# State-space groups: the last dense steps of the next group go around the norm

## The chip, the cores and the metric

The kernel runs on one core of one Trainium2 chip. The metric is the device time of one execution in microseconds (us). Engines in the text: TensorE (PE in the rows; PEld is its weight load), VectorE (DVE), ScalarE (ACT), GpSimd (POOL), and SyncE (SP), which here issues most DMAs.

## The reference

The reference is one inference step of a hybrid decoder on 1024 prompt tokens and 8 sample tokens, 1032 in all: gated DeltaNet heads, a Mamba-2 state-space mixer, cross-attention to a memory and an MLP. The change lies in the state-space mixer, cut here to what matters:

```python
xs_, Bm, Cm = split_cols(silu(causal_dwconv(xbc) + ssm_conv_b), ...)
y_b, ssm_S_new = ssd_chunked(xs_, dt, A, Bm, Cm, state)      # y = C.B * L @ (x dt) + C @ S, chunk after chunk
y_b = (y_b + ssm_D[:, None] * xs_) * silu(z)
y_b = rmsnorm(y_b by group, ssm_norm_w)                      # 8 groups of 256 columns
```

## The kernel before

**The stage.** The state-space mixer is worked through in eight groups (g = 0 to 7; the first and the last written out, 1 to 6 a loop). Each group has 128 columns of B, 128 of C, 256 of x and 256 of z: six weight tiles of 1024 x 128, which are projected from the input on TensorE. The projections of group g + 1 are interleaved with the rest of group g, by hand: `fill(step)` stands at fixed places in PE's program and issues the number of dense steps that `SFILL` gives for that place.

**Dense steps, parts, tiles.** A dense step (function `bcxz`, `project_parts`) is three matmuls of 128 x 128 against 128 x 344 tokens (high times high, high times low, low times high). Eight steps make a part: one weight tile on a third of the tokens, collected in one PSUM bank (0, 1 or 2), and copied out by ScalarE (L1869 for x, B, C, L1872 for z). Three parts make a tile, six tiles (18 parts, 144 steps) a group. A part may start when the part three before it has been copied.

**The order on PE in a group** (function `body`, L1327 to L1408): transposes of the last raw rows (`rw`, L1338), fill; transposes of B (`tb`, L1343), fill; transposes of x (`tx`, L1348), fill; small transposes (L1353) and C·B (`cb`, L1356), fill; the scan's chunks c = 0 to 7 (L1363 state update, L1371 and L1375 outputs, L1382 transposes of z), a fill behind each; the final state (`fs`, L1386), fill; broadcasts for the sample tokens (L1392); fill("norm"); the norm's matmul (`n8`, L1399), which waits for VectorE's squares (`y8sq_ready`); the transposes of the scaled y (`to0` to `to3`, L1406), each of which waits for two of ScalarE's eight scaled chunks (`ys_ready`, L2017).

**The order on ScalarE.** Each `evac(step)` copies the parts that end in that fill. Behind the norm: n8's square root, the eight scalings (L2017), the parts of "norm", tanh of the next z twice (L1886), then in the next group the copy of rw (L1584, `move`), the parts of "rw", the copies of tb, `decays(g, 0)`, and so on. `high_weights` copies a loaded weight slab to its high part (L1618); its place between the fills is fixed. In the scan:

```python
for c in range(NC):
    evac(f"scan{c}")
    if more and c in (0, 2, 5):
        high_weights((6 * g, W_SSM + (9, 10, 11)[c // 2]))
    if c == 2:
        decays(g, 3)
```

`decays(g, q)` (L1904, L1908) makes the decay factors of the chunks 2q and 2q + 1, for which VectorE waits in `weights(q)` (L2614). VectorE calls weights(0), (1), (2) ahead of the scan and weights(3) behind chunk 3, and has convolution steps of the next group between the chunks.

**The order on SP.** One queue, with waits in order. A slab is loaded when PE has finished the tile two before it:

```python
def load_slab(base, it, k, src):
    wait(sp, proj_full, 3 * it + 3 * (base + k - 1))
    ...
    sp.dma_start(slabv[k % 2], src).then_inc(slab_loaded[k % 2], 16)
```

In a group the queue holds: `row_stores(g)` (six small stores, L774 and L775, which wait for ScalarE's copy of rw), `stores(g - 1)` (the sample states, L783, and the previous group's y, L791 and L794), the slabs of tiles 2, 3, 4 and 5 of group g + 1 and 0 and 1 of group g + 2 (L622), and loads of decay rows (L759) and states (L798) between them. VectorE waits for the stores of y (`yb_stored`) before it writes yt again at L2600, and L2600 gives back the banks that C·B needs.

GpSimd makes the low parts of the weights (L2999) and scales the sample states (L3069).

Of the kernel before, what the change touches and what calls it, by code (L numbers as in the profile page):

```python
# [14 lines left out]
def wait(eng, sem, value):  # L15

    if isinstance(value, int) and value <= 0:
        return
    eng.wait_ge(sem, value)
# [64 lines left out]
def hybrid_step(nc, io):  # L84
# [11 lines left out]
    NC = T // P  # L96
# [28 lines left out]
    with ExitStack() as ctx:  # L125
# [395 lines left out]
            snames += [(f"su{c}", 5 + c % 2), (f"y{c}", 3 + c % 2)] + ([(f"tz{c // 2}", 7)] if c % 2 else [])  # L521
        snames += [("fs", 7), "bb0", "bb1", "cc0", "cc1", "n8", "to0", "to1", "to2", "to3"]
        ssm_plan = Banks(gdn_plan.next_base(GH_N), snames)
        SFILL = {"rw": 8, "tb": 8, "tx": 16, "cb": 24, "scan": 8, "fs": 8, "decode": 0, "norm": 16}
        SSTEPS = ["rw", "tb", "tx", "cb"] + [f"scan{c}" for c in range(NC)] + ["fs", "decode", "norm"]

        def sfills(step):
            n = lambda s: SFILL[s.rstrip("0123456789")]
            i = SSTEPS.index(step)
            return sum(n(s) for s in SSTEPS[:i]), sum(n(s) for s in SSTEPS[:i + 1])  # L530

# [4 lines left out]
        def kfills(step):  # L536

            i = KSTEPS.index(step)
            return sum(KFILL.get(s, 8) for s in KSTEPS[:i]), sum(KFILL.get(s, 8) for s in KSTEPS[:i + 1])
# [425 lines left out]
        def _(pe):  # L965
# [287 lines left out]
            def bcxz(g, m0, m1):  # L1253

                project_parts(6 * g, W_SSM, m0, m1, lambda u, n: (proj_taken, 18 * g + (A_SSM + 3 * u + n - 2)),
                              6 * [(xh, xl)])
# [4 lines left out]
            def memory_rows():  # L1261

                pe.wait_ge(memtok_scaled, MT)
                for m in range(MEM_T):
                    t, j, b = m // 2, m % 2, m % 3
                    wait(pe, memt_taken, m - 2)
                    for i in range(4):
                        mm = pe.transpose(psum[:, b, i * P:(i + 1) * P],
                                          memtok[:, t, (4 * j + i) * P:(4 * j + i + 1) * P], ident[:, :])
                    mm.then_inc(memt_full, 1)  # L1270

            def keys_values(m0, m1):

                for m in range(m0, m1):
                    s, k = m // KT, m % KT
                    if k == 0:
                        if s == 0:
                            pe.wait_ge(memt_taken, MEM_T)
                        pe.wait_ge(slab_loaded[(W_KV + s) % 2], 16 * ((W_KV + s) // 2 + 1))
                        pe.wait_ge(proj_taken, A_KV + s - 2)  # L1280
                    mm = pe.matmul(psum[:, s % 3, 0:M_N], slabv[(W_KV + s) % 2][:, k, :], mn[:, k, :],  # L1281
                                   start=(k == 0), stop=(k == KT - 1))
                    if k == KT - 1:
                        mm.then_inc(proj_full, 3)
# [42 lines left out]
            def body(g, more):  # L1327
                def fill(step):
                    if more:
                        bcxz(g + 1, *sfills(step))  # L1330
                    elif step == "tx":
                        memory_rows()
                    elif step in KSTEPS:
                        keys_values(*kfills(step))
# [60 lines left out]
                if more:  # L1395
# [2 lines left out]
                hand(G, "n8", g, lambda bk: (  # L1398
                    pe.matmul(bk[:, 0:NB], ones[:, :], sq8[:, q * NB:(q + 1) * NB], start=(q == 0), stop=(q == 1))  # L1399
                    for q in range(2)))  # L1400
                if not more:
                    fill("norm")
                for p in range(4):
                    pe.wait_ge(ys_ready, NC * g + 2 * p + 2)
                    hand(G, f"to{p}", g, lambda bk, p=p: (
# [170 lines left out]
        def _(act):  # L1576
# [9 lines left out]
            def evacuate(h, a, z):  # L1586

                for g in range(a, z):
                    u, n = g // 3, g % 3
                    act.wait_ge(proj_full, 12 * h + g + 1)  # L1590
                    if u < 3:
                        if n == 0:
                            wait(act, conv_done, 3 * (h - 1) + u + 1)
                        act.activation(raw[u][:, 3 + n * GW:3 + (n + 1) * GW], psum[:, n, 0:GW], ACT.Copy
                                       ).then_inc(proj_taken, 1)
                    else:
                        if n == 0:
                            wait(act, gate_ready, h)
                        act.activation(ggr[:, n * GW:(n + 1) * GW], psum[:, n, 0:GW], ACT.Copy, scale=0.5
                                       ).then_inc(proj_taken, 1)  # L1600
# [275 lines left out]
            def stanh(g, u):  # L1876
                if u < 4:
                    act.wait_ge(sconv_done, 4 * g + u + 1)
                    wait(act, stanh_used, 4 * g + u)
                    act.activation(stnh, sconv[u], ACT.Tanh).then_inc(stanh_ready, 1)  # L1880
                else:
                    act.wait_ge(proj_taken, 18 * g + (A_SSM + 3 * u + 3))
                    if not (isinstance(g, int) and g == 0):
                        act.wait_ge(bank_full[G.bank("tz3")], G.after("tz3", g - 1))
                        act.wait_ge(yz_ready, 4 * g)
                    act.activation(zs[u - 4], zraw[u - 4], ACT.Tanh).then_inc(ztanh_ready, 1)  # L1886
# [70 lines left out]
            def body(g, first, more, then):  # L1957
                def evac(step):
                    if more:
                        a, z = sfills(step)  # L1960
                        evacuate(g + 1, a // 8, z // 8)
                    elif step in KSTEPS:
                        a, z = kfills(step)
                        keys_values(a // KT, z // KT)

                wait(act, srw_stored, 96 * g)
                wait(act, stf_stored, 32 * g)
                move(G, "rw", g, srw[0:11, :], lambda bk: bk[0:11, :])
                evac("rw")
                for j in range(2):  # L1970
                    move(G, f"tb{j}", g, half(btok, j), lambda bk: bk.rearrange("p (c i) -> p c i", c=4))
                if not more:
                    memory_squares()
                    memory_rows()
                act.wait_ge(shs_ready, g + 1)
                decays(g, 0)
                evac("tb")
                if more:
                    high_weights((6 * g, W_SSM + 7))
                act.activation(ecs, shs[:, 0:NC * HPG], ACT.Exp).then_inc(ecs_ready, 1)  # L1980
                decays(g, 1)
                evac("tx")
                if more:
                    high_weights((6 * g, W_SSM + 8))
                decays(g, 2)
                evac("cb")
# [6 lines that stand above are left out]
                    if more and c in (2, 4, 6):  # L1993
                        stanh(g + 1, c // 2 - 1)
                    if c >= 2:
                        squares(g, c - 2)
                for c in range(NC - 2, NC):
                    squares(g, c)
                act.wait_ge(srw_stored, 96 * g + 96)
                move(G, "fs", g, stf, lambda bk: bk[:, 0:2 * P])  # L2000
                act.wait_ge(bank_taken[G.bank("fs")], G.after("fs", g))
                for q in range(2):
                    act.dma_start(p_out[:, bass.ds(2 * g + q, 1)].rearrange("p o n -> p (o n)"), cols(stf, q)
                                  ).then_inc(stf_stored, 16)
                evac("fs")
                if then:
                    high_weights((6 * g, W_SSM + 12))
                if more:
                    stanh(g + 1, 3)
                act.wait_ge(ysq_ready, NC * g + NC)  # L2010
                act.activation(ssq, ssq, ACT.Sqrt, scale=1.0 / (2 * P), bias=eps[:, :]).then_inc(yroot_ready, 1)
                evac("decode")
                move(G, "n8", g, r8[:, 0:NB], lambda bk: bk[:, 0:NB], ACT.Sqrt, scale=1.0 / (2 * P), bias=eps[:, :])
                act.wait_ge(yrn_ready, g + 1)
                for c in range(NC):
                    part_ = yt[:, 2 * P * c:2 * P * (c + 1)]
                    act.activation(part_, part_, ACT.Copy, scale=srn[:, c:c + 1]).then_inc(ys_ready, 1)  # L2017
                evac("norm")
                if more:
                    stanh(g + 1, 4)  # L2020
                    stanh(g + 1, 5)
                else:
                    memory_tokens()
# [1157 lines left out]
```

## Time and profile before

| | |
|---|---|
| median of 3 runs | 3571.55 us (3570.78 to 3578.92) |
| profiled execution | 3571.93 us, its span 3570.2 us |
| mean granted clock of TensorE | 0.956 of full speed |
| busy share of the span | PE 95%, PEld 90%, DVE 47%, ACT 29%, POOL 27% |
| stage of the state-space groups | about 1316 to 2160 us of the span |

The times of the rows are counted from the start of the span. A busy share is a mean over many stages with different limits. Matmuls overlap by their fill, so the rows of one run of matmuls can be longer than their distance.

### The profile page before, as it was taken

The numbers are of one execution on the slowest core, as the hardware profiler recorded it, in microseconds if no ns is written. First come the engines' busy times: TensorE is split into PE (matmuls) and PEld (weight loads), VectorE is DVE, ScalarE is ACT, GpSimd is POOL, SyncE is SP. The second block draws the span as 40 slices with busy tenths as digits, with TensorE's granted clock in tenths as the row PEclk, the third lists the DMA queues.
The fourth block names the chain that finished last, engine by engine and source line by source line (L and its number), as shares of the span: only waits on it lengthen the run. The fifth ranks groups of instructions, "written<-read, shape, count | busy, mean of one in ns | idle before, by whom it ended". The sixth has DMA issues, their size and how long they took to land.

```text
span 3570.2 us, 54760 instructions
## 1 busy us (share of the span) xinstructions
PE 3376.4 (95%) x21375; PEld 3230.8 (90%) x21375; DVE 1687.7 (47%) x2656; ACT 1024.4 (29%) x2240; POOL 972.3 (27%) x438
## 2 busy tenths in 40 slices
PE   8899999998899999999999988999889999999998
PEld 7889998988799999999998977999758999999998
DVE  5655566565310057877787853132243242323133
ACT  5333233333221133344444333021231110101010
POOL 3221222221112221221122101213323444444442
PEclk9999999998899999999999999999888999999999
DMA  4111011111032222333332256223121111111111
GB/s 131 50 43 43 22 44 42 48 42 36 19 119 72 78 82 57 89 86 85 86 84 76 80 162 213 71 95 101 49 110 42 48 48 47 46 43 47 47 47 66
DMA packets 339221, 249.59 MB, mean 70 GB/s; under 512 B 13652, under 2 KB 320413, under 8 KB 339029
## 3 DMA queue, kind: packets, MB, share of 16 engines
q1 hardware_dynamic: 323310, 228.32, 21.4%
q10 hardware_dynamic: 15792, 19.60, 1.5%
q8 instruction: 84, 1.38, 0.2%
q14 instruction: 35, 0.29, 0.0%
HBM read 201.57 MB, written 46.78 MB: 70 GB/s over the span
## 4 chain that ended last, share of the span: by engine, by line
PE 74%; DVE 14%; ACT 4%; issue 4%; DMA 3%; POOL 1%; ACTq 0%; DVEq 0%; SPq 0%; POOLq 0%
PE psum L1467 8%; PE psum L1469 8%; PE psum L1468 8%; PE psum L1026 8%; PE psum L1028 8%; PE psum L1027 8%; PE psum L1152 4%; PE psum L1321 2%; PE psum L1323 2%; PE psum L1322 2%; DVE arena L2194 2%; PE psum L1143 1%; PE psum L1529 1%; PE psum L1281 1%; DMA slab<-in_w_in_dram 1%
## 5 line engine op out<-in xcount | busy, mean ns | idle before, releaser
L1026 PE MATMUL psum<-xh,whe 128*128 128x344 f32 x2304 | 785.9, 341 | 8.7 <-POOL wle L2999 5.1
L1027 PE MATMUL psum<-xl,whe 128*128 128x344 f32 x2304 | 752.3, 327 | 0.0
L1028 PE MATMUL psum<-xh,wle 128*128 128x344 f32 x2304 | 751.8, 326 | 0.0
L2999 POOL TENSOR_TENSOR wle<-slab,whe 128x1024 fp32r<-128x1024 f32 x104 | 262.9, 2528 | 1467.5 <-ACT whe L1618 1467.5
L1026 PEld LDWEIGHTS psum<-xh,whe 128*128 128x128 f32 x2304 | 448.8, 195 | 13.5 <-issue 6.2
L1027 PEld LDWEIGHTS psum<-xl,whe 128*128 128x128 f32 x2304 | 448.9, 195 | 0.6
L1028 PEld LDWEIGHTS psum<-xh,wle 128*128 128x128 f32 x2304 | 446.8, 194 | 0.0
L3089 POOL TENSOR_SCALAR wparts<-slab 128x1024 fp32r<-128x1024 f32 x80 | 221.9, 2773 | 500.9 <-POOLq L68 500.9
L1467 PE MATMUL psum<-at,wparts 128*128 128x344 f32 x960 | 307.9, 321 | 5.2 <-DVE r L2908 5.2
L1469 PE MATMUL psum<-at,wparts 128*128 128x344 f32 x960 | 306.7, 319 | 0.0
L1468 PE MATMUL psum<-xlow,wparts 128*128 128x344 f32 x960 | 306.2, 319 | 0.0
L1467 PE MATMUL psum<-hB,wparts 128*128 128x344 f32 x768 | 245.6, 320 | 0.0
L1468 PE MATMUL psum<-r,wparts 128*128 128x344 f32 x768 | 245.4, 320 | 0.0
L1469 PE MATMUL psum<-hB,wparts 128*128 128x344 f32 x768 | 244.9, 319 | 0.0
L3090 POOL TENSOR_TENSOR wparts<-slab,wparts 128x1024 fp32r<-128x1024 f32 x80 | 207.5, 2594 | 6.7
L1584 ACT ACTIVATE arena<-psum 128x512 f32<-128x512 f32 (+6 forms) x240 | 110.9, 484 | 330.2 <-PE psum L1159 174.9
L1467 PEld LDWEIGHTS psum<-at,wparts 128*128 128x128 f32 x960 | 180.8, 188 | 6.6 <-DVE r L2908 6.2
L2137 ACT ACTIVATE arena<-psum 128x344 f32 (+1 forms) x96 | 43.6, 454 | 481.6 <-PE psum L1469 481.6
L1469 PEld LDWEIGHTS psum<-at,wparts 128*128 128x128 f32 x960 | 180.9, 188 | 0.0
L1468 PEld LDWEIGHTS psum<-xlow,wparts 128*128 128x128 f32 x960 | 180.0, 188 | 0.0
L2411 DVE TENSOR_TENSOR arena<-arena,psum 128x512 f32<-128x512 f32 x144 | 99.0, 687 | 123.2 <-PE psum L1152 122.1
L1468 PEld LDWEIGHTS psum<-r,wparts 128*128 128x128 f32 x768 | 144.5, 188 | 0.0
(420 smaller groups left out, 6604.7 us busy)
## 6 DMA issues: line engine op xcount, KB each, us to landing
slab<-in_w_in_dram SPq DMA_DIRECT2D x96, 512.0 KB, 3.9
arena<-d_rows SPq DMA_DIRECT2D x40, 512.0 KB, 5.5
slab<-in_w_ff_up_dram SPq DMA_DIRECT2D x32, 512.0 KB, 3.9
slab<-in_w_ff_down_dram SPq DMA_DIRECT2D x32, 512.0 KB, 3.6
out_dram<-arena SPq DMA_DIRECT2D x24, 512.0 KB, 4.5
arena<-in_state_ssm_dram SPq DMA_DIRECT2D x16, 512.0 KB, 6.0
d_yb<-arena SPq DMA_DIRECT2D x16, 512.0 KB, 4.6
slab<-in_w_ssm_up_dram SPq DMA_DIRECT2D x16, 512.0 KB, 3.7
```

What stands on the lines that cost most here:

```text
L1026: pe.matmul(out, w_hi, a_hi, start=(k == 0), stop=False)
L1027: pe.matmul(out, w_hi, a_lo, start=False, stop=False)
L1028: mm = pe.matmul(out, w_lo, a_hi, start=False, stop=(k == KT - 1))
L1152: pe.matmul(cols(bk, i), cols(Pp, 4 * j + i), cols(src, 4 * j + i), start=True, stop=True) for i in range(4)))
L1467: pe.matmul(out, w_hi, x_hi, start=(k == 0), stop=False)
L1468: pe.matmul(out, w_hi, x_lo, start=False, stop=False)
L1469: mm = pe.matmul(out, w_lo, x_hi, start=False, stop=(k == KT - 1))
L1584: act.activation(dst, src(got(plan, name, it)), func, **kw).then_inc(bank_taken[plan.bank(name)], 1)
L2411: give(G, f"{kind}{S}_{j}", dve.tensor_tensor(half(dst, j), half(X, j), bk, ALU.subtract))
L2999: pool.tensor_tensor(rounded(wle[slot]), slab[slot][:, :], whe[slot], ALU.subtract).then_inc(wlo_ready, 1)
L3089: do(pool.tensor_scalar(rounded(wh[slot]), slab[slot][:, :], 1.0, None, ALU.mult))
L3090: pool.tensor_tensor(rounded(wl[slot]), slab[slot][:, :], wh[slot], ALU.subtract).then_inc(w_split, 1)
```

## The change

Four steps each are taken from the fills behind `rw` and `tb` (8 to 4 each). Four are added to "norm" (16 to 20), and four go to a new place, "last", behind n8 and ahead of to0. The order of the 144 steps stays, so every part that follows ends one fill later. ScalarE copies the part that ends in "last" behind those of "norm". A group without a successor keeps fill("norm") where it was.

```diff
-        SFILL = {"rw": 8, "tb": 8, "tx": 16, "cb": 24, "scan": 8, "fs": 8, "decode": 0, "norm": 16}
-        SSTEPS = ["rw", "tb", "tx", "cb"] + [f"scan{c}" for c in range(NC)] + ["fs", "decode", "norm"]
+        SFILL = {"rw": 4, "tb": 4, "tx": 16, "cb": 24, "scan": 8, "fs": 8, "decode": 0, "norm": 20, "last": 4}
+        SSTEPS = ["rw", "tb", "tx", "cb"] + [f"scan{c}" for c in range(NC)] + ["fs", "decode", "norm", "last"]
...
                 hand(G, "n8", g, lambda bk: (
                     pe.matmul(bk[:, 0:NB], ones[:, :], sq8[:, q * NB:(q + 1) * NB], start=(q == 0), stop=(q == 1))
                     for q in range(2)))
-                if not more:
-                    fill("norm")
+                fill("last" if more else "norm")
                 for p in range(4):
                     pe.wait_ge(ys_ready, NC * g + 2 * p + 2)
...
                 evac("norm")
                 if more:
+                    evac("last")
                     stanh(g + 1, 4)
                     stanh(g + 1, 5)
```

## Rows read from the trace of the kernel before

**Rows 1.** Waits on PE over the span: us in total, times, longest

```profile
PE psum L1399 <- DVE tables L2685: 14.3, 7, 4.4
```

**Rows 2.** Timeline of PE: start, us, instruction, idle before and its releaser

```profile
1624.55 0.61 PE L1399 MATMUL psum<-tables,ones 128*128 128x8 f32 x4 [1.37 <-DVE tables L2685]
1626.38 3.67 PE L1406 MATMUL psum<-ident,arena 128*128 128x128 f32 x16 [1.23 <-ACT arena L2017]
...
1630.56 0.64 PE L1026 MATMUL psum<-xh,whe 128*128 128x344 f32 x1
...
1635.15 1.04 PE L1343 MATMUL psum<-ident,arena 128*128 128x128 f32 x8
1635.94 0.41 PE L1026 MATMUL psum<-xh,whe 128*128 128x344 f32 x1
...
1639.80 1.91 PE L1348 MATMUL psum<-ident,arena 128*128 128x128 f32 x16
...
1649.56 2.05 PE L1356 MATMUL psum<-arena 128*128 128x128 f32 x16
...
1730.10 0.61 PE L1399 MATMUL psum<-tables,ones 128*128 128x8 f32 x4 [1.33 <-DVE tables L2685]
```

**Rows 3.** Timeline of ScalarE in the same group

```profile
1625.36 3.29 ACT L2017 ACTIVATE arena<-arena,tables 128x256 f32<-128x256 f32 x8
...
1632.57 0.57 ACT L1584 ACTIVATE tables<-psum 11x512 f32<-11x512 f32 x1
...
1674.04 0.46 ACT L1869 ACTIVATE arena<-psum 128x344 f32<-128x344 f32 x1 [4.58 <-PE psum L1028]
1679.65 0.46 ACT L1869 ACTIVATE arena<-psum 128x344 f32<-128x344 f32 x1 [5.15 <-PE psum L1028]
1680.01 1.05 ACT L1618 ACTIVATE whe<-slab 128x1024 fp32r<-128x1024 f32 x1
...
1683.43 1.06 ACT L1908 ACTIVATE arena<-arena 128x1024 f32<-128x1024 f32 x1
```

**Rows 4.** Timeline of SP: DMA issues (the last row merges two issues)

```profile
1633.39 0.29 SPq L774 DMA_DIRECT2D out_dram<-tables  x1
...
1641.67 0.51 SPq L794 DMA_DIRECT2D d_yb<-arena  x1
...
1674.25 17.39 SPq L622 DMA_DIRECT2D slab<-in_w_in_dram  x2
```

**Rows 5.** DMA issues, 1641.5 to 1642.5 and 1674 to 1675: KB, us to landing

```profile
d_yb<-arena SPq DMA_DIRECT2D x1, 4.0 KB, 3.4
...
slab<-in_w_in_dram SPq DMA_DIRECT2D x1, 512.0 KB, 3.8
```

**Rows 6.** Timeline of VectorE in the same group

```profile
1648.82 2.48 DVE L2600 TENSOR_TENSOR arena<-psum,dcol 128x512 f32<-128x512 f32 x4 [0.30 <-DVE tables L2595]
...
1658.05 1.23 DVE L2614 TENSOR_TENSOR arena<-arena 128x1024 f32<-128x1024 f32 x1
...
1684.94 1.72 DVE L2614 TENSOR_TENSOR arena<-arena 128x1024 f32<-128x1024 f32 x1 [0.24 <-DVE arena L2652]
```

**Rows 7.** Windows of 1 us: busy of each engine, PEclk, DMA share, GB/s

```profile
1731.00:1732.00 1.00, 0.07 (x1) 0.08 (x2) 0.63 (x4) 1.00 (x4) 0.00 (x0) 0.59 1.10 327
...
1738.00:1739.00 1.00, 1.00 (x8) 1.00 (x8) 0.79 (x5) 0.69 (x2) 0.00 (x0) 1.00 0.00 0
```

**Rows 8.** The chain that ended last, C·B in two groups: start, us, instruction

```profile
1438.80 2.05 PE psum L1356 x16
...
1964.52 2.05 PE psum L1356 x16
```

**Rows 9.** Timeline of PE, n8 in three other groups

```profile
1414.14 1.02 PE L1399 MATMUL psum<-tables,ones 128*128 128x8 f32 x4 [2.67 <-DVE tables L2685]
...
1939.89 1.01 PE L1399 MATMUL psum<-tables,ones 128*128 128x8 f32 x4 [4.44 <-DVE tables L2685]
...
2043.86 0.61 PE L1399 MATMUL psum<-tables,ones 128*128 128x8 f32 x4 [0.20 <-DVE tables L2685]
```

## The prediction

> **What bounds the kernel.** The page's slices show TensorE (PE) busy almost throughout, an average over stages, so I went to PE's waits to see where the stage of the state-space groups loses time. Seven groups carry dense steps of the next group; the norm's matmul, L1399, waits in all seven, 14.3 us in sum [rows 1]. Then I followed one period through the timeline of each engine, with L1399 as its mark (n8): from 1624.55 to 1730.10, 105.55 us [rows 2]; the mean of six periods is (2043.86 - 1414.14)/6 = 104.95 us [rows 9].
>
> The reader is to see a loop in which the lead passes from engine to engine. n8 lets ScalarE scale y; the transposes to0 to to3 follow at 1626.38, then rw, eight dense steps (1630.56 to 1635.15), tb, eight more (1635.94 to 1639.80), x's transposes at 1639.80 and C·B at 1649.56 [rows 2]. PE sets the pace from there to the scan's chunk 3. From weights(3) at 1684.94 [rows 6] VectorE sets it, until y's squares release the next n8, for which PE has waited 1.33 us [rows 2]. So dense steps ahead of x's transposes lie on the loop, and those ahead of n8 lie partly in a wait. From this the change should gain. The question is what else is tied to the position of these steps.
>
> **What is moved.** All 144 steps stay and no instruction is added. Each part (eight steps) ends one slot later in the order: the one that ended behind rw ends behind tb, and the last ends behind n8, so that ScalarE copies one part more behind y's scaling.
>
> *From n8 to x's transposes and C·B.* Before, 15.25 and 25.01 us [rows 2]. After: n8 takes about 0.4, the four steps of "last" half of 3.86, 1.93. ScalarE scales meanwhile, eight copies in 3.29 us from 1625.36 [rows 3], the last done at n8 + 4.1; so the 1.23 us that PE waits ahead of to0 [rows 2] are filled, and to3 ends at about n8 + 4.7 at full clock. Then rw 0.4 (0.5 at half clock, from 1626.38 + 3.67 to 1630.56), 1.93, tb 0.79, 1.93: x's transposes at n8 + 9.75, 5.5 us earlier, and C·B, 9.76 us behind them, could start at n8 + 19.5.
>
> *Stores of y, queued on SP.* VectorE's first write to yt in a group (L2600, 1648.82 [rows 6]) waits until the previous group's y has landed in memory. SP issues these stores behind six row stores, which wait for ScalarE's copy of rw at 1632.57 [rows 3]; that stands behind y's scaling, the copies of parts and z's tanh, none of which the change shortens. First row store 1633.39, last y store 1641.67 [rows 4], landed 3.4 us later [rows 5]: 1645.07, or n8 + 20.52. Now this is free, 3.75 us ahead of L2600. After the change ScalarE's extra part (0.4; L1869's rows have 0.46 [rows 3]) makes it n8 + 20.9; L2600 starts at 21.0, and C·B, which needs the banks that L2600 gives back, 0.74 later [rows 2, 6]: n8 + 21.75. So PE stands still for 2.2 us at C·B, with the dense steps of "cb" and the scan queued behind it. Of 5.5 us, 3.26 remain in this group. Over the six groups that follow an n8, C·B came 23.60 to 25.11 us behind it (the first 24.66, the last 24.63 [rows 8, 9]), 147.6 in sum, against 6 x 21.75 = 130.5: 17.1 us gained. Bounds: 13.5 us more if the stores stay hidden, 6 less if they land 1 us later.
>
> *Weights, queued on SP and ScalarE.* The slab for the fifth of a group's six weight tiles is asked for when PE has finished the third. That was with scan1's part, copied at 1674.04, asked for at 1674.25 [rows 3, 4], well ahead of ScalarE's copy of the slab at 1680.01. Now the third tile ends with scan2's part, copied at 1679.65: asked for at 1679.86, landed 3.8 us later [rows 5], 1683.66. ScalarE's copy of the slab stands right behind scan2's part and ahead of decays(3), so it starts 3.65 us later, and decays(3), which ended at 1683.43 + 1.06 = 1684.49 [rows 3], ends at 1688.14. Behind it on ScalarE stand the tanh of the next B and the squares; who waits at once is VectorE: weights(3) started at 1684.94 [rows 6] and now starts at 1688.2. That is 3.26 us where VectorE sets the pace: 6 x 3.26 = 19.6 us. Bounds: 0 if VectorE has slack behind it that I don't see; 6 us more if the landing takes 1 us longer.
> The other slabs shift too, but have cover. The third tile's is asked for when tx's steps end, n8 + 9.75 + 1.7 + 7.7 = 19.1, lands at 23.1, and decays(2) ends 4.5 later (as from 1680.01 to 1684.49), 27.6; weights(2) started 9.2 behind L2600 [rows 6], so at 30.2. The fourth's lands 4.0 us behind cb's last part, and ScalarE copies it one chunk of the scan behind (5.6 us from 1674.04 to 1679.65). The sixth's and the next group's first delay only work that VectorE asks for later. I put these at nothing; without cover each costs at most another 3.3 us.
>
> *n8 itself.* PE has 1.93 us more to do ahead of it, while VectorE's chain from weights(3) to it is unchanged. The wait there was 1.37 and 1.33 us in the groups shown [rows 2] and 1.39 in one like them; 2.67, 4.44 and 0.20 in three others [rows 9], 2.94 in the seventh. So PE comes late in four, by 0.6 + 0.6 + 0.5 + 1.7 = 3.4 us; in the others the wait covers it. If every wait covered it: 0.
>
> *First group.* No stores of y precede it: x's transposes come 3.9 us earlier, weights(3) is held 3.3 later; I count 0.
>
> Sum: -17.1 + 19.6 + 3.4 = +6 us. The profiled execution took 3571.93 us (1.7 around its span of 3570.2), 0.4 over the median, so 3577 us.
>
> **The clock.** After some 2.6 us in which PE did little but n8, the granted clock fell: its mean is 0.59 from 1731 to 1732, and only in 1738 to 1739 is it 1.00 again [rows 7]. The eight steps from 1630.56, in the same place a group earlier, took 4.59 us where the next eight took 3.86 [rows 2]. The loop now forgives this behind n8 (2.2 us of slack ahead of C·B), but the new standstill at C·B has dense steps behind it that are on the loop. The Trainium skill (TensorE: Matmul & The Clock Gate, section "Why this matters for your kernels") says that an idle gap between bursts of matmuls sends the array back to half rate. The trace agrees at n8, and shows no such fall at once behind the last group's gap of 0.20 us; by that rule the time would be the first rival's.
>
> **Rivals.**
> 1. *The clock falls at C·B.* The standstill of 2.2 us, with two small transposes ahead of it, is nearly as long as that after which the clock fell at n8 [rows 7]. For it to cost as much as there, 7 us at half clock, means 3.5 us lost a group, and half of that if it is over sooner: times six, 10 to 21 us more, 3587 to 3598. It decides from about 1 us a group.
> 2. *The stores stay hidden, weights(3) is still held.* If y lands 2.3 us earlier than I count, C·B keeps its 5.5: 3577 - 13.5 = 3563.
> 3. *The slab doesn't hold weights(3).* The stores cost what I say, but ScalarE reaches decays(3) in time: 3577 - 19.6 = 3557. Against it: the copy at 1680.01 stands ahead of decays(3) on one engine.
> 4. *Neither holds,* and the change does what its words say: 3577 - 13.5 - 19.6 = 3544. For it, PE's waits are where the steps go [rows 1]; against it, both queues.
>
> **How the numbers follow.** Forecast 0.42 (own range 3568 to 3586); rival 1 0.23; rival 2 0.11; rival 3 0.10; rival 4 0.14. A measurement of this kernel tells 0.3%, 10.7 us, from no change: faster is below 3561, slower above 3582. Faster: rivals 3 and 4 and 0.03 of rival 2, 0.27. Slower: rival 1 and 0.07 of the forecast, 0.30. Same: the rest, 0.43. The range leaves out most of rival 4 and the tail of rival 1: 3550 to 3595.
>
> **What would show it.** Right: PE's waits at L1399 and L1406 shrink; a new wait of about 2 us stands at L1356, behind L2600; ScalarE waits some 3.6 us for a slab at the copy ahead of a group's last decays, and VectorE's weights(3) starts some 3.3 us later behind its chunk 3; a period stays near 105 us. Wrong: a period of 99 to 102 us without one of these waits (rivals 2 to 4), or half clock in the dense steps behind C·B (rival 1).

## The result, and the profile after

The changed kernel takes 3586.57 us (median of 20 runs, 3582.33 to 3597.15), the kernel before 3576.75 us in 20 runs (3570.75 to 3587.14): a ratio of 1.003, with a 95% interval of 1.0022 to 1.0038. It is slower by 8 to 14 us, which is little, but the interval does not reach 1.

PE's waits over the whole span, the view of [rows 1] (us in total, times, longest):

```profile
PE psum L1375 <- DVE tables L2634: 20.5, 7, 3.0
...
PE psum L1356 <- DVE arena L2600: 10.2, 8, 1.9
...
PE psum L1399 <- DVE tables L2685: 4.9, 4, 2.8
...
PE psum L1338 <- ACT arena L1871: 3.1, 7, 0.5
```

The wait at n8 (L1399) fell from 14.3 to 4.9 us, and the one at to0 (now L1405) is gone. C·B (L1356) waits in its place, and so does L1375, the outputs of the scan's chunk 5, which had waited 5.0 us and now waits 20.5. (Lines of the functions between L1401 and L2016 are one lower than before.) The kernel before:

```profile
PE psum L1375 <- DVE tables L2634: 5.0, 7, 0.8
```

The same group as in [rows 2], on PE. n8 is at 1636.93, the next at 1743.54:

```profile
1636.93 0.58 PE L1399 MATMUL psum<-tables,ones 128*128 128x8 f32 x4
...
1639.34 2.37 PE L1405 MATMUL psum<-ident,arena 128*128 128x128 f32 x16
1642.16 0.60 PE L1338 MATMUL psum<-ident,arena 128*11 128x128 f32 x4 [0.44 <-ACT arena L1871]
...
1647.23 1.91 PE L1348 MATMUL psum<-ident,arena 128*128 128x128 f32 x16
...
1656.50 0.38 PE L1353 MATMUL psum<-ident,arena 128*8 128x128 f32 x2
1658.62 2.05 PE L1356 MATMUL psum<-arena 128*128 128x128 f32 x16 [1.73 <-DVE arena L2600]
...
1704.34 0.70 PE L1375 MATMUL psum<-tables,arena 128*128 128x256 f32 x2 [2.99 <-DVE tables L2634]
...
1743.54 0.61 PE L1399 MATMUL psum<-tables,ones 128*128 128x8 f32 x4 [0.43 <-DVE tables L2685]
```

The transposes of y run without a pause, x's transposes start 10.30 us behind n8 instead of 15.25, and C·B 21.69 us behind it instead of 25.01. Over the six groups that follow an n8, C·B comes 21.24 to 22.49 us behind it, 130.5 us in sum instead of 147.6. VectorE in this group, the view of [rows 6]:

```profile
1647.87 4.87 DVE L2578 TENSOR_TENSOR arena<-psum,shs 128x512 f32<-128x512 f32 x8 [2.14 <-PE psum L1348]
1652.66 1.36 DVE L2582 TENSOR_SCALAR tables<-arena,tables 128x8 f32<-128x8 f32 x1
...
1656.84 0.24 DVE L2595 COPY tables<-arena 128x8 f32<-128x8 f32 x2
1657.87 2.48 DVE L2600 TENSOR_TENSOR arena<-psum,dcol 128x512 f32<-128x512 f32 x4 [0.78 <-DMA d_yb<-arena]
...
1691.79 0.69 DVE L2652 TENSOR_TENSOR arena<-arena,psum 128x512 f32<-128x512 f32 x1 [0.19 <-DVE arena L2646]
1697.13 1.92 DVE L2614 TENSOR_TENSOR arena<-arena 128x1024 f32<-128x1024 f32 x1 [4.66 <-ACT arena L1907]
```

The two new waits stand where the queues put them: L2600 behind the store of y (d_yb), weights(3) at 1697.13 behind the decays (L1907). The second stands in all six groups, the first in four of them; in the other two L2600 follows L2595 as in the kernel before. SP shows the last store of y and the request for the fifth tile's slab; ScalarE what waits for that slab:

```profile
1654.39 0.49 SPq L794 DMA_DIRECT2D d_yb<-arena  x1
...
1688.84 0.37 SPq L622 DMA_DIRECT2D slab<-in_w_in_dram  x1
```

```profile
1692.60 1.07 ACT L1617 ACTIVATE whe<-slab 128x1024 fp32r<-128x1024 f32 x1 [3.51 <-DMA slab<-in_w_in_dram]
1693.57 2.44 ACT L1903 ACTIVATE arena<-arena,shs 128x128 f32<-128x128 f32 x8
1696.04 1.06 ACT L1907 ACTIVATE arena<-arena 128x1024 f32<-128x1024 f32 x1
```

To see where the time went I cut a period into three legs on VectorE's timeline: A from the end of y's squares (L2685) to the start of L2600, B from there to the start of weights(3), C from there to the end of the next y's squares. Means of six periods in us, with all kernels that follow:

| kernel | A | B | C | period |
|---|---|---|---|---|
| before (two repeats agree within 0.03) | 23.97 | 36.12 | 44.85 | 104.94 |
| changed | 21.37 | 39.23 | 45.23 | 105.83 |
| changed, two repeats | 21.39, 21.42 | 39.31, 39.25 | 44.96, 45.22 | 105.65, 105.89 |
| e1: decays ahead of the slab's copy | 21.42 | 34.85 | 47.59 | 103.85 |
| e2: y's stores ahead of the rows | 20.97 | 39.32 | 45.20 | 105.48 |
| e3: e1 and e2 | 20.81 | 34.85 | 47.50 | 103.15 |
| e4: before, with e1's and e2's orders | 23.39 | 34.87 | 47.87 | 106.13 |
| e5: e3, GpSimd's states early | 20.71 | 34.84 | 44.78 | 100.34 |
| e6: before, states early | 23.37 | 36.13 | 42.97 | 102.47 |
| e7: changed, states early | 21.17 | 39.61 | 42.62 | 103.40 |
| e8: before, four of the eight steps moved | 22.02 | 37.50 | 45.34 | 104.86 |

The change took 2.60 us from A and gave 3.11 to B and 0.38 to C: +0.89 us a period, +5.3 over six.

### The profile page after: what moved, and what is told of

Same layout as the page of the kernel before. It is cut to its first block, busy times and chain, and to the rows that moved or that the text cites. A ratio compares the mean times of both kernels' runs of the same rounds, so it can differ in the third digit from the quotient of the medians.

```text
span 3585.1 us, 54775 instructions
## 1 busy us (share of the span) xinstructions
PE 3384.8 (94%) x21375; PEld 3236.9 (90%) x21375; DVE 1699.4 (47%) x2656; ACT 1023.6 (29%) x2240; POOL 967.0 (27%) x438
## 3 DMA queue, kind: packets, MB, share of 16 engines
q8 instruction: 84, 1.38, 0.2%
## 4 chain that ended last, share of the span: by engine, by line
PE 75%; DVE 10%; ACT 6%; issue 4%; DMA 4%; POOL 1%; SPq 1%; ACTq 0%; DVEq 0%; POOLq 0%
PE psum L1466 8%; PE psum L1468 8%; PE psum L1467 8%; PE psum L1026 8%; PE psum L1028 8%; PE psum L1027 8%; PE psum L1152 4%; PE psum L1321 2%; PE psum L1323 2%; PE psum L1322 2%; DMA slab<-in_w_in_dram 2%; DVE arena L2194 1%; PE psum L1143 1%; PE psum L1528 1%; PE psum L1281 1%
## 5 line engine op out<-in xcount | busy, mean ns | idle before, releaser
L2999 POOL TENSOR_TENSOR wle<-slab,whe 128x1024 fp32r<-128x1024 f32 x104 | 257.9, 2479 | 1494.0 <-ACT whe L1617 1494.0
L1617 ACT ACTIVATE whe<-slab 128x1024 fp32r<-128x1024 f32 x104 | 110.2, 1060 | 215.4 <-DMA slab<-in_w_in_dram 196.9
```

The lines of the kernel that those rows point to most:

```text
L1617: act.activation(rounded(place[index[1] % 2]), slab[index[1] % 2][:, :], ACT.Copy).then_inc(whi_ready, 1)
L2999: pool.tensor_tensor(rounded(wle[slot]), slab[slot][:, :], whe[slot], ALU.subtract).then_inc(wlo_ready, 1)
```

## Experiments

My theory was that two queues eat what PE gains: y's stores on SP (A) and the fifth tile's slab (B). The rival was that the stage's end follows something else, so that mending the queues would give nothing.

**e1, the slab.** The changed kernel; ScalarE makes decays(3) ahead of the slab's copy.

```diff
                 for c in range(NC):
                     evac(f"scan{c}")
-                    if more and c in (0, 2, 5):
-                        high_weights((6 * g, W_SSM + (9, 10, 11)[c // 2]))
                     if c == 2:
                         decays(g, 3)
+                    if more and c in (0, 2, 5):
+                        high_weights((6 * g, W_SSM + (9, 10, 11)[c // 2]))
```

> The changed kernel with ScalarE's copy of the fifth tile's slab put behind decays(3) instead of ahead of it; all else as changed. Theory (two queues eat the gain): VectorE's wait of some 4.7 us for decays(3) goes, the wait of PE for su4's bank ahead of chunk 5's output (2.75 to 3.04 us) goes with it, the wait at C·B stays (about 1.7 us); a period falls from 105.6 to about 102.5 us, and the time is 10 to 15 us under the kernel before (ratio 0.996 to 0.997). Rival (PE's dense work and its clock set the period, the slab wait is only cover): VectorE reaches n8 earlier but waits there for PE, a period stays at 105 or more, ratio 1.000 to 1.003.

Measured: 3573.67 us against 3578.71, ratio 0.9991 (0.9978 to 1.0003). The wait for decays(3) is gone: B is 34.85 instead of 39.23, under the 36.12 of the kernel before. But C grew by 2.36 us. The slab's place is the cause of the loss in B; over half of the gain is given back in C, which I had not expected, and the time lies between the two forecasts.

**e2, the stores.** The changed kernel; SP issues the previous group's stores ahead of the six row stores.

```diff
-                row_stores(g)
                 if not first:
                     stores(g - 1)
+                row_stores(g)
```

> The changed kernel with SP's stores of the previous group's states and y put ahead of the six row stores, so that they don't wait for ScalarE's copy of rw; all else as changed. Theory: y lands over 5 us earlier, PE's wait at C·B (1.2 to 1.9 us in most groups) falls to the 0.3 us that L2600 itself costs, decays(3) still waits for the slab; a period of about 104.2, the time 2 to 4 us under the kernel before (ratio 0.999). Rival (the wait at C·B is only a shifted wait and its removal is taken back at weights(3) because the slab's time is fixed by other work): ratio as changed, 1.003.

Measured: 3584.24 us, ratio 1.0017 (1.0005 to 1.003). A fell by 0.40 us, not by the 2.25 us (6 x 2.25 = 13.5) that the prediction gave for stores that stay hidden, and C·B still waits 0.76 to 1.24 us for L2600, where I had expected 0.3. So y's stores were only the last of several things to be late there.

**e3, both.**

> The changed kernel with both orders mended (decays(3) ahead of the slab's copy on ScalarE, stores of y ahead of the row stores on SP). Theory: both waits gone, a period of 101 to 102 us, the time some 20 to 25 us under the kernel before (ratio 0.993 to 0.994). Rival (PE or VectorE takes over at n8): gains do not add, ratio not under that of the better single one by more than 0.001.

Measured: 3569.61 us, ratio 0.9982 (0.9969 to 0.9996). My theory missed: a period takes 103.15 us, not 101 to 102, and the ratio is 0.0009 under that of e1, which is what the rival said. The gain on the kernel before is some 6 us (0.0018 of 3578.71), not the 28 of rival 4 (3572 - 3544): A is 3.16 us shorter, B 1.27, C 2.65 longer.

**e4, both orders without the moved steps.** The kernel before with the edits of e1 and e2.

> The kernel before with both orders mended and no dense step moved. Theory: the stores had 3.75 us and the slab had cover there, so nothing changes, ratio 1.000 within 0.001. Rival (the two orders are worth something by themselves, so the gain of the version with both is theirs): ratio 0.995 or so.

Measured: 3593.28 us, ratio 1.0045 (1.0031 to 1.006): slower, which I had not expected. B fell by 1.25 us and C rose by 3.02. So the two orders cost time by themselves, and against e4, which shares them, the moved steps of e3 gain 2.98 us a period. VectorE and GpSimd around weights(3), first in the kernel before, then in e4:

```profile
1681.13 2.41 POOL L2999 TENSOR_TENSOR wle<-slab,whe 128x1024 fp32r<-128x1024 f32 x1 [9.21 <-ACT whe L1618]
1682.12 1.71 DVE L2646 TENSOR_TENSOR arena<-arena,tables 128x256 f32<-128x256 f32 x1
1683.48 4.94 POOL L3069 TENSOR_TENSOR arena<-arena,tables 128x1024 f32<-128x1024 f32 x2
...
1686.59 2.92 DVE L2194 SCALAR_TENSOR_TENSOR arena<-arena,tables 128x1024 f32<-128x1024 f32 x1
```

```profile
1692.03 0.42 DVE L2646 TENSOR_TENSOR arena<-arena,tables 128x256 f32<-128x256 f32 x1
...
1693.57 1.23 DVE L2614 TENSOR_TENSOR arena<-arena 128x1024 f32<-128x1024 f32 x1 [0.24 <-ACT arena L1908]
1694.71 3.41 DVE L2194 SCALAR_TENSOR_TENSOR arena<-arena,tables 128x1024 f32<-128x1024 f32 x1
1698.04 1.86 DVE L2196 SCALAR_TENSOR_TENSOR arena<-tables,arena 128x8 f32<-128x8 f32 x1
...
1701.27 1.81 DVE L2631 TENSOR_TENSOR tables<-tables,shs 128x256 f32<-128x256 f32 x1 [0.23 <-DVE arena L2527]
```

```profile
1694.47 2.56 POOL L2999 TENSOR_TENSOR wle<-slab,whe 128x1024 fp32r<-128x1024 f32 x1 [12.64 <-ACT whe L1618]
1697.00 5.80 POOL L3069 TENSOR_TENSOR arena<-arena,tables 128x1024 f32<-128x1024 f32 x2
```

Away from GpSimd's work L2194 takes 1.28 us, L2196 0.22 and L2631 0.43. In e4 they take 3.41, 1.86 and 1.81, 5.15 us more in sum. In the kernel before L2614 and L2194 are stretched there, from 1.23 to 1.72 [rows 6] and from 1.28 to 2.92 us, 2.13 in sum: the difference is the 3.02 by which C rose. In e4 L2194 starts 0.24 us behind GpSimd's L2999 and ends at 1698.12, 1.09 behind that one's end: it looks as if it had waited and then run. The Trainium skill (SBUF — State Buffer, section "SBUF: two separate sides") says that VectorE and GpSimd lock a shared pair of ports, for a VectorE instruction with two SBUF inputs too, and that whoever comes second waits for the whole instruction; the 3.41 us agree within 0.2: a wait to the end of L2999 (2.32 us) and 1.28 of its own make 3.60. With the slab's copy behind the decays, the fifth tile's low weights (L2999) had moved from ahead of weights(3) to behind it. That is also why B falls under its value in the kernel before: there L2646, just ahead of weights(3), takes 1.71 us beside these low weights, in e4 0.42.

**e5 to e7, that cause by itself.** If this is it, GpSimd's scaling of the sample states (L3069, 4.9 us, which runs beside weights(3) in the kernel before too) must cost time in every version, and gain when it is put where VectorE doesn't lead: behind the third tile's low weights.

```diff
-                for index in range(7, 11):
+                for index in range(7, 9):
                     if more:
                         low_weights((6 * g, W_SSM + index))
                 pool.wait_ge(shx_ready, g + 1)
...
-                for index in range(11, 12 + then):
+                for index in range(9, 12 + then):
```

e5 is e3 with this edit, e6 the kernel before with it alone, e7 the changed kernel with it alone.

> The version with both orders mended, and GpSimd's scaling of the sample states put behind the third tile's low weights instead of behind the fifth's, so that it runs ahead of the scan, where VectorE waits for PE. Theory (with the slab wait gone GpSimd's low weights and state scaling fall on VectorE's convolution steps and slow them: from weights(3) to y's squares 47 to 48.5 us against 45.0 before): that stretch falls to 44 to 45.5 us, a period from 103.1 to about 101, ratio 0.994 to 0.996. Rival (PE's late arrival at n8 sets the period, VectorE's slower stretch is cover): the stretch falls but n8 then waits for nothing on VectorE's side, a period stays at 103, ratio 0.998.

> The kernel before with only GpSimd's scaling of the sample states moved in the same way. Theory (contention): from weights(3) to y's squares 42.5 to 43.5 us instead of 45.0, the wait at n8 shrinks, a period about 1.5 us shorter, ratio 0.997 to 0.999. Rival (VectorE's stretch is not what n8 waits for, or the scaling hurts as much where it is put): ratio 1.000 to 1.002.

> The changed kernel with only GpSimd's scaling of the sample states moved in the same way, both queues as changed. Theory (queues set the period, contention adds): the waits at C·B (1.7 us) and for decays(3) (4.6 us) stay, from weights(3) to y's squares about 43.5 instead of 45.5 us, ratio 1.000 to 1.001. Rival (PE sets it): ratio 1.003.

Measured, against 3578.27 us: e5 3551.37, ratio 0.9932 (0.9916 to 0.9948); e6 3560.68, 0.9951 (0.9937 to 0.9966); e7 3569.81, 0.9971 (0.9959 to 0.9982). All three gain, e6 and e7 more than I expected. C falls by 2.72 us from e3 to e5, by 1.88 from before to e6, by 2.61 from changed to e7. In e6 the work hasn't shrunk, only moved:

```profile
1648.86 5.13 POOL L3069 TENSOR_TENSOR arena<-arena,tables 128x1024 f32<-128x1024 f32 x2
```

```profile
1652.35 2.72 DVE L2614 TENSOR_TENSOR arena<-arena 128x1024 f32<-128x1024 f32 x1
...
1680.39 1.23 DVE L2614 TENSOR_TENSOR arena<-arena 128x1024 f32<-128x1024 f32 x1 [0.24 <-DVE arena L2652]
```

It now stretches weights(1) from 1.23 to 2.72 us, which costs nothing, since B stays at 36.13; weights(3), at 1680.39, takes 1.23 us instead of 1.72 [rows 6].

The traces bear the cause out in every version. I added up, within C, by how much VectorE's instructions take longer than the same ones away from GpSimd (by over 0.1 us each): 5.2 us a period in the kernel before, 5.5 in the changed one, 7.8 to 8.2 in e1, e3 and e4, 5.1 in e5, 3.1 and 3.0 in e6 and e7. Each instruction so stretched lies beside one of GpSimd's. What is left of C is 39.7 to 40.0 us in every trace, and VectorE's idle time in it 2.8 to 3.1. So C's differences are GpSimd's.

This also says what the moved steps are worth. On top of the early states, e7's period is 0.94 us longer than e6's, as the changed kernel's is 0.89 longer than that of before. With the queues mended as well (e5), it is 2.13 shorter than e6's; how much of this is the orders' alone was not run with the early states. The ratios of e5 and e6 point the same way, but their intervals overlap. e5 is the fastest version found, 0.7% under the kernel before; e6, without the change, has most of that.

**e8, half the distance.** The kernel before with four of the eight steps moved.

```diff
-        SFILL = {"rw": 8, "tb": 8, "tx": 16, "cb": 24, "scan": 8, "fs": 8, "decode": 0, "norm": 16}
+        SFILL = {"rw": 4, "tb": 8, "tx": 16, "cb": 24, "scan": 8, "fs": 8, "decode": 0, "norm": 20}
```

> Half of the change: four of the eight steps, taken behind rw alone and put into norm ahead of n8 (4, 8, ... 20), no fill behind n8. The third tile then ends in the middle of scan2's steps. Theory: x's transposes 1.9 us earlier, C·B at about n8 + 23, later than y's stores need, so no wait there; the slab for the fifth tile is asked for some 1.9 us ahead of the end of scan2's steps, so decays(3) waits 1.7 and weights(3) 1.3 us; the rest goes to n8, where PE is later: ratio 0.999 to 1.001. Rival (any shift of the steps out of the loop's lead pays in proportion): 0.996.

Measured: 3577.31 us, ratio 1.0001 (0.9991 to 1.0011). A gives 1.95 us, B takes 1.38, C 0.49: nothing is left, as expected, though I had looked for the rest at n8 and it went to C. The wait in B grows by degrees with the distance.

**The two kernels again.** The profiles left open why the changed kernel's span is 14.9 us longer (3585.1 against 3570.2) when the stage is only some 6 us longer.

> The changed kernel once more, for what its one profile leaves open: 9 of the 14.9 us between the two spans lay ahead of the stage, where nothing was changed, and the medians differ by 9.8 us where the stage differs by 5.85. If the 9 us are chance: the stage (first transposes of rw to the last n8) again 733.6 us within 1, and its start anywhere from 1316 to 1328. If the change does something ahead of the stage: a start near 1325 again, 9 us behind that of the kernel before.

> The kernel before once more. Chance: stage 727.8 us within 1, its start anywhere from 1316 to 1328. Rival: start near 1316 again.

> As the changed kernel once more: stage 733.6 us within 1; its start anywhere from 1316 to 1328 by chance, near 1325 by the rival.

> As the kernel before once more: stage 727.8 us within 1; its start anywhere from 1316 to 1328 by chance, near 1316 by the rival.

Measured, from the start of the first transpose of rw (L1338) to that of the last:

| | first us | last us | between | span us |
|---|---|---|---|---|
| before | 1316.1, 1321.5, 1328.6 | 2049.0, 2054.6, 2061.7 | 732.9, 733.1, 733.1 | 3570.2, 3575.4, 3583.0 |
| changed | 1325.1, 1314.0, 1329.2 | 2064.2, 2053.5, 2070.2 | 739.1, 739.5, 741.0 | 3585.1, 3576.6, 3593.8 |

(Single runs of 3578.27 and 3595.55 us for the changed kernel, 3577.15 and 3584.73 for the one before.) The start varies by 12.5 us with the kernel before and by 15.2 with the changed one, and the two ranges overlap, so the 9 us ahead of the stage were chance. The stage is longer by 6.8 us in the mean. To the last n8, as the expectations measure it, it is 727.8, 727.9 and 727.9 us before and 733.6, 734.1 and 735.4 us changed, the last 0.8 more than they allow. Behind it the means differ by 1.4 us more (1522.5 against 1521.1), in two of three profiles; where, I didn't find. That makes 8.2 us, within the interval of the medians (1.0022 to 1.0038 of 3576.75, 8 to 14 us).

## Why the prediction was right

The forecast (3577 us; +6 on the profiled execution) came out as +5.3 us over the six periods, +9.8 between the medians. The measured 3586.57 us lies 0.6 us above its own range (3568 to 3586) and within the wide one; 5.2 us of the distance to 3577 are the starting point, the median of 3 runs where 20 have 3576.75. The direction and both waits were right. That the sum came so close is partly luck: over six periods its terms -17.1, +19.6 and +3.4 came out as -17.1, +18.7 and +1.5, and C, put at nothing, added 2.3. Of its steps:

*From n8 to C·B, right in its number, half wrong in its reason.* C·B was to come at n8 + 21.75 and came at n8 + 21.69, and the six groups' sum of 130.5 us is the predicted one; net of n8's lateness A was to lose 2.28 us ((17.1 - 3.4)/6) and lost 2.60. The stores were right too: the last was issued at 1654.39, and L2600 started at 1657.87, 3.5 us later. What failed is the step "L2600 starts at 21.0" as the stores' doing alone, with 9.75 us from n8 to x's transposes and 9.76 from there to C·B. x's transposes came at 10.30, for 0.44 of which the transposes of rw wait for ScalarE's copy of the extra part (L1871). And VectorE needs 10.64 us from there to L2600 (1647.23 to 1657.87) instead of 9.02 [rows 2, 6]. Of those 1.62 us the stores are 0.48 (an idle 0.78 instead of 0.30), and 1.14 are L2582, which takes 1.36 us instead of 0.22. Here it is in the kernel before, in a row not shown so far, and GpSimd's low weights in both kernels, before first:

```profile
1645.22 0.22 DVE L2582 TENSOR_SCALAR tables<-arena,tables 128x8 f32<-128x8 f32 x1
```

```profile
1641.66 2.40 POOL L2999 TENSOR_TENSOR wle<-slab,whe 128x1024 fp32r<-128x1024 f32 x1 [28.54 <-ACT whe L1618]
```

```profile
1651.59 2.40 POOL L2999 TENSOR_TENSOR wle<-slab,whe 128x1024 fp32r<-128x1024 f32 x1 [23.22 <-ACT whe L1617]
```

GpSimd's 2.40 us lay beside L2578, which reads PSUM (4.87 us in either kernel); now they end at 1653.99, and L2582 ends at 1654.02. So C·B did come 2.2 us behind the n8 + 19.5 from which the prediction counts, but from three causes: 0.55 ahead of x's transposes, 1.14 in L2582, 0.48 from the stores. (PE itself stands still for 1.73 us here, 0.67 to 1.93 in the six groups, not 2.2.) The stores alone would have held L2600 to the same time, which makes the size right; without them the other two remain. That is why e2, which takes the stores away, gained 0.40 us a period, where rival 2 had 2.25. That GpSimd's work is what stretches L2582 shows across the traces: it ends 0.03 to 0.04 us behind L2999 wherever L2999 still runs, be it after 0.73 us or after 1.36, and takes 0.22 where L2999 has ended, as in e8 (GpSimd's row first):

```profile
1646.56 2.40 POOL L2999 TENSOR_TENSOR wle<-slab,whe 128x1024 fp32r<-128x1024 f32 x1 [25.21 <-ACT whe L1618]
```

```profile
1650.12 0.22 DVE L2582 TENSOR_SCALAR tables<-arena,tables 128x8 f32<-128x8 f32 x1
```

*Weights(3), right.* The slab was asked for at 1688.84 and its copy started at 1692.60, 3.76 us later (predicted 3.8); weights(3) came 39.26 us behind L2600 instead of 36.12, 3.14 us more (predicted 3.26). e1 shows the cause, and e8 its growth with the distance. Against the same kernel without the slab's hold (e1) the loss is larger, 4.38 us; 1.3 of it don't show in the difference to the kernel before, because the fifth tile's low weights left L2646 (see e4). ScalarE waits for slabs in other places too, without a cost in B that I could see.

*n8, right in kind, too large.* PE is late for n8 in some groups: it waits in four of seven, 4.9 us in all. The size can be read from the end of y's squares to n8, as here in the group with the longest delay, 1.4 us:

```profile
1423.42 0.17 DVE L2685 TENSOR_TENSOR tables<-tables 128x16 f32<-128x16 f32 x1
```

```profile
1424.97 0.51 PE L1399 MATMUL psum<-tables,ones 128*128 128x8 f32 x4
```

Over the six periods this distance is 2.2 us in sum instead of 0.7: 1.5 us, not 3.4 (2.4 and 1.0 in the two repeats).

*C, a missing term.* I took the stretch from weights(3) to n8 as unchanged. It is, within 0.4 us a period, in the changed kernel (2.3 us over six, about as much as n8's term was too large), but not as soon as anything moves GpSimd's work: 47.5 to 47.9 us with three low weights and the states in it (e1, e3, e4), 44.8 with three and no states (e5), 43.0 and 42.6 with two and none (e6, e7). The prediction gave GpSimd's work no price; it doesn't mention it.

*Rivals.* Rival 1 was wrong in its place. Windows of the changed kernel (us, busy of PE, PEld, DVE, ACT, POOL, granted clock, DMA share, GB/s):

```profile
1656.00:1660.00 4.00, 2.27 (x19) 1.91 (x18) 3.18 (x7) 0.46 (x1) 0.00 (x0) 1.00 0.68 189
1660.00:1664.00 4.00, 4.00 (x29) 4.00 (x29) 3.65 (x6) 2.63 (x7) 1.49 (x1) 1.00 1.06 281
...
1705.00:1709.00 4.00, 4.00 (x19) 4.00 (x18) 3.58 (x8) 0.00 (x0) 0.00 (x0) 0.57 0.00 0
```

At C·B the clock stays at 1.00 (2.4 GHz) behind a wait of 1.73 us, and so it does in the windows around C·B of the other five groups. It falls behind the wait of 2.99 us at chunk 5, to a mean of 0.57, near the lower level of 1.2 GHz, and in the same place of the other five, to 0.57 to 0.60. The Trainium skill (TensorE: Matmul & The Clock Gate, section "Why this matters for your kernels") advises against idle gaps between bursts of matmuls, behind which the array is back at half rate. The second place agrees. The first shows that not every gap does this; the page doesn't say it of every gap, as the prediction did. The second place is in leg C, where VectorE leads. Rivals 2 and 4 were priced too high: with both queues mended the gain is 6 us (e3), not 28, because leg A doesn't fall under 20.55 us even then (the shortest legs of e2, e3 and e5 are 20.55 to 20.62; in e3 x's transposes mostly start 10.2 to 10.4 us behind n8 and L2600 10.1 to 10.2 behind them, with L2582 stretched) and because of C. Rival 3 is e1 done by hand: it was to give 15 us, and by its interval e1 lies between 8 us faster and 1 slower.

## What to carry to other kernels

Moving work on one engine moves everything that is released by its position: here one part later on TensorE meant a slab asked for 5.5 us later (30.97 us behind L2600 instead of 25.43 [rows 4, 6]), and a copy that stood ahead of an unrelated decay on ScalarE. Ask of each such queue what stands behind the late item, and put what the leading engine needs ahead of it. Then look at which engine leads in each stretch and what GpSimd does beside it: 5 us of GpSimd's work put beside another stretch gained 0.5% on the kernel before, eight dense steps moved with both their queues mended 0.2%, because the mended orders put GpSimd's work where VectorE leads (e4).

## What the runs showed of the hardware

In these traces VectorE's instructions from SBUF to SBUF stretch beside GpSimd's tensor instructions: 1.28 to 3.41 us (L2194), 0.22 to 1.86 (L2196), 1.23 to 2.72 (L2614), 0.22 to 1.36 (L2582, eight columns). Two that read PSUM kept their time beside it (L2578 4.87 us in either kernel; L2652 0.69 at 1684.01 in the kernel before, beside L3069 at 1683.48). GpSimd's L3069 stretched as well, from 4.94 us in the kernel before to 5.80 in e4.
